# Who issues the experts' down weights: moving 120 weight transfers from SyncE's queue to ScalarE's in a mixture-of-experts kernel

## The chip, the cores and the metric

One core of a Trainium2 chip runs the whole kernel. The metric is the device time of one execution in microseconds (us), lower is better. The engines are TensorE (PE in the profile; its weight loads PEld), VectorE (DVE), ScalarE (ACT), GpSimd (POOL) and SyncE (SP). A "q" behind an engine's name (SPq, ACTq) marks an instruction of its sequencer, such as the issue of a DMA transfer; transfers are carried by 16 DMA engines that all queues share.

## The reference

One layer of a hybrid transformer trunk for 512 tokens of width 1024, in float32. First comes a mixing block (projection, gated MLP, latent attention, output projection), then a mixture of experts, which matters here:

```python
w, eidx = top 8 of 64 experts per token          # sigmoid scores, group limited
for each expert e:
    hg, hu = t @ w_gate[e], t @ w_up[e]          # 1024 -> 256 each
    routed += (silu(hg) * hu * combine[:, e]) @ w_down[e]   # 256 -> 1024
out = x + g2 * (routed + shared_expert(t))
```

Each expert has 3 MB of float32 weights: gate 1 MB, up 1 MB, down 1 MB. With 8 of 64 experts per token an expert gets 64 tokens on average, and the kernel handles up to 128 of them in one block.

## The kernel before

The mixing block, the routing and the shared expert run up to about 350 us of the span; the 64 experts take the rest. The order of every engine's work is written out by hand, with semaphores between the engines. `every_expert` calls each engine's `step(E)` for experts 0 to 3 unrolled (`HEAD = 4`), 4 to 59 in a hardware loop of four experts a turn, and 60 to 63 unrolled again. `E` is the expert, `after(E, d)` the one d later, `num(E)` its number.

**Weights.** SyncE loads an expert's gate and up weights in two halves of the contraction (`w_gu[half]`, two transfers of 512 KB each, gate then up, on one semaphore) and its down weights (`w_d`) in two transfers of 512 KB. All six go into SyncE's one queue, in the order half 0, half 1, then the down weights of the expert before. There are four buffers of each. Before it issues half 0 of E, SyncE waits until PE is done with half 0 of E-4; the same holds for half 1, and for the down weights (`d_mm`).

**ScalarE** rounds the weights to a shorter format (`gu_high`, `d_high`: `gate_up_high` at L1296, `down_high` at L1302), reading them where they landed. `gu_high[half]` and `d_high` have one buffer each. It also rounds the transposed rows (`xeT_high`), the hidden values (`hwT_high`, L1326) and computes the silu.

**VectorE** subtracts the rounded part and leaves the remainder (`gu_low`, `d_low`, `xeT_low`, `hwT_low`; all of them have line L1735, in a helper), forms the hidden product `hw` and copies the result out (`oute`, L1771).

**TensorE** multiplies in three passes (high x high, high x low, low x high; L643 to L645) and one chunk in plain float32 (L938). Its step for E is: transpose the hidden values of E, gate and up of E+1, transpose the rows of E+2 (L928), down of E.

**GpSimd** gathers the rows of each expert from DRAM by index (`xe`, L583) and adds the result into the output by index (`out<-oute`, L589). A scatter is issued only when the one before it has landed. The gather of E+3 stands in GpSimd's order between scatter E-1 and scatter E.

`apart(eng, name)` is one increment of a semaphore that nobody waits for; it stands between a wait and a transfer.

Of the kernel before, what the change touches and what calls it, by code (L numbers as in the profile page):

```python
# [46 lines left out]
def trunk_kernel(nc, a, out):  # L47
# [14 lines left out]
    IN = a["w_in"].shape[2]  # L62
    LAT = IN - 2 * GW
    NE, _, FF = a["w_exp_gate"].shape[1:]
    FC = FF // P
    EG = NE // N_GROUPS
# [12 lines left out]
    with ExitStack() as ctx:  # L79
# [4 lines left out]
        def at(name, kb, shape, dt=F32):  # L84

            return nc.alloc_sbuf_tensor_at(name, shape, dt, offset=base + int(kb * KB))

        def sem(name):
            return ctx.enter_context(nc.semaphore(name))
# [92 lines left out]
        w_d = [at(f"w_d{i}", kb, [P, FC, D]) for i, kb in enumerate(D_AT)]  # L182
# [116 lines left out]
        ld_d = [sem(f"ld_d{i}") for i in range(4)]  # L299
# [14 lines left out]
        def num(E, d=0):  # L314
            m, r = E
            return r + d if m is None else m * 4 + (r + d)

        def fours(E):

            m, r = E  # L320
            return r // 4 + 1 if m is None else m + (r // 4 + 1)

        def after(E, d):
            return E[0], E[1] + d

        def exists(E):
            return E[0] is not None or E[1] < NE

        def first(E):

            return E[0] is None and E[1] == 0

        def unrolled(E, r):

            return E[0] is None and E[1] == r

        def wait(eng, s, value):

            if not isinstance(value, int) or value > 0:
                eng.wait_ge(s, value)  # L340

        apart_sem = {"sp": sem("sp_apart"), "pool": sem("pool_apart")}

        def apart(eng, name):

            eng.sem_inc(apart_sem[name], 1)

        HEAD = 4

        def every_expert(eng, step):  # L350

            for r in range(HEAD):
                step((None, r))
            with eng.Fori(0, (NE - 2 * HEAD) // 4) as m:
                for r in range(4):
                    step((m, HEAD + r))
            for r in range(NE - HEAD, NE):
                step((None, r))

        def extra_blocks(eng, step):  # L360

            eng.wait_ge(list_ok, 2)
            n = eng.value_load(nextra[0:1, 0:1], min_val=0, max_val=MAXX)
            with eng.If(n > 0):
                with eng.Fori(0, n) as i:
                    step(i)
            return n

        def ada_buffer(j):

            n = j - ADA_FIRST
            return n % 3, 32 * (n // 3 + 1) + 16
# [61 lines left out]
        def _(sp):  # L434
            sp.dma_start(cT[:], a["c"].rearrange("b (p c) -> p (b c)", c=C)).then_inc(ld["c"], 16)
            w_in_v = a["w_in"][0].rearrange("(p c) n -> p c n", c=C)
            for n in range(ADA_FIRST):
                s, k0 = divmod(n, 2)
                src = w_ada_v[:, k0 * HK:(k0 + 1) * HK, s * D:(s + 1) * D]
# [9 lines left out]
            for j in range(ADA_FIRST, ADA):  # L449
                i, _ = ada_buffer(j)  # L450
# [33 lines left out]
            def load_gate_up(e, i, half):  # L484

                for m, w in enumerate(("w_exp_gate", "w_exp_up")):
                    src = a[w][0, bass.ds(e, 1)].rearrange("o (p c) n -> p (o c) n", c=C)[:, half * HC:(half + 1) * HC, :]
                    sp.dma_start(w_gu[half][i][:, m], src).then_inc(ld_gu[half][i], 16)  # L488

            def load_down(e, i):  # L490
                src = a["w_exp_down"][0, bass.ds(e, 1)].rearrange("o (p c) n -> p (o c) n", c=FC)
                for j in range(FC):
                    sp.dma_start(w_d[i][:, j], src[:, j]).then_inc(ld_d[i], 16)  # L493

            def down_step(E):
                wait(sp, d_mm, num(E, -3))
                apart(sp, "sp")
                load_down(num(E), E[1] % 4)

            def step(E):  # L500
                if unrolled(E, 3):
                    sp.wait_ge(st_x, 16 * T)
                for half in range(2):
                    wait(sp, (gu_mm0, gu_mm)[half], num(E, -3))
                    apart(sp, "sp")
                    load_gate_up(num(E), E[1] % 4, half)
                if unrolled(E, 0):
                    sp.wait_ge(h2T_tr, 2 * T)
                    sp.wait_ge(st_h2, 16 * T)
                    sp.dma_start(ws_d[:], a["w_sh_down"][0].rearrange("(p c) n -> p c n", c=FC)).then_inc(ld["wsd"], 16)  # L510
                    return
                if unrolled(E, 1):
                    sp.wait_ge(rt_mm, 1)
                down_step(after(E, -1))
                if unrolled(E, 3):
                    sp.wait_ge(sgu_mm, T)

            every_expert(sp, step)
            down_step((None, NE - 1))

            def extra(i):
                e = sp.value_load(list_i[0:1, bass.ds(i, 1)], min_val=0, max_val=NE - 1)
# [6 lines left out]
            n = extra_blocks(sp, extra)  # L529
# [508 lines left out]
        def _(act):  # L1038
# [58 lines left out]
            for t in range(T):  # L1097
                for m, (n0, n1) in enumerate(lat_cuts):
                    i = t * NL + m
# [18 lines left out]
            for high, _, whole in ups:  # L1118
                act.copy(high, whole).then_inc(wup_high_ok, 1)
# [148 lines left out]
            for t in range(T):  # L1268
                if t == 1:
                    std2(T - 1)  # L1270
                for half in range(2):
                    i = 2 * t + half
# [25 lines left out]
            def down_high(i, loads, n):  # L1298
                act.wait_ge(ld_d[i], loads)
                wait(act, d_mm, n)  # L1300
                for m in range(2):
                    act.copy(d_high[:, m], w_d[i][:, m]).then_inc(d_high_ok, 1)  # L1302

            def row_weights(E):
                b = E[1] % 4
                act.wait_ge(ld_xe[b], times(fours(E), 16))
                act.copy(slots[b][:, 1:2], xe[b][:, bass.ds(num(E, D), 1)]).then_inc(w_ok, 1)
# [10 lines left out]
            def silu(i, n, free):  # L1318
                act.wait_ge(gu_mm, n + 1)
                wait(act, hw_ok, free)  # L1320
                act.activation(sgate[i][:], bank[2 + i][:, 0:FF], ACT.Silu).then_inc(silu_ok, 1)

            def hidden_high(n):
                act.wait_ge(hwT_tr, n + 1)
                wait(act, d_mm, n)
                act.copy(hwT_high[:], bank[7][:, 0:FC * P].rearrange("p (j n) -> p j n", j=FC)).then_inc(hwT_high_ok, 1)  # L1326

            def gate_up_high_of(half, E):
                gate_up_high(half, E[1] % 4, times(fours(E), 32), num(E))

            def down_high_of(E):
                down_high(E[1] % 4, times(fours(E), 16 * FC), num(E))

            def rows_high_of(E):
                if not (E[0] is None and E[1] < 2):
                    act.wait_ge(gu_mm, num(E, -1))
                row_weights(E)
                rows_high(E[1] % 2, num(E))
# [38 lines left out]
            def step(E):  # L1377
                E1, E2 = after(E, 1), after(E, 2)
                hidden_high(num(E))
                if exists(E2) and not first(E):  # L1380
                    gate_up_high_of(0, E2)
                if exists(E1):
                    silu(E1[1] % 2, num(E1), num(E1, -1))
                if exists(E2):
                    rows_high_of(E2)
                if exists(E2) and not first(E):
                    gate_up_high_of(1, E2)
                if exists(E1):
                    down_high_of(E1)

            every_expert(act, step)

            def extra(i):
# [489 lines left out]
def times(n, by):  # L1883

    return n * by
# [14 lines left out]
```

## Time and profile before

| | |
|---|---|
| median of 3 runs | 1020.1 us (1018.49 to 1020.48) |
| the profiled execution | 1018.98 us, span 1017.2 us |
| PE busy | 941.7 us, 93% |
| DVE busy | 828.9 us, 81% |
| ACT busy | 599.2 us, 59% |
| POOL busy | 266.0 us, 26% |
| SyncE's hardware queue | 250.66 MB in 72144 packets |
| mean granted TensorE clock | 0.980 |

The busy shares are averages over the whole span. What a change in the expert loop is worth has to be read from the loop, which is not uniform: the first twenty experts, a middle stretch and the last twenty wait for different things. All times below are counted from the start of the span. Durations of a DMA issue are those of the sequencer; the data lands later, and views of a tile give that as "DMA to landing".

### The profile page before, as it was taken

What the parts mean: (1) busy time and instruction counts of PE and PEld (TensorE: products, weight loads), DVE (VectorE), ACT (ScalarE), POOL (GpSimd) and SP (SyncE); (2) the same over time, 40 slices, a digit from 0 to 9 for tenths busy, and PEclk for the clock granted to TensorE, in tenths of its full rate; (3) what the DMA queues carried; (4) which work ended last, traced back from release to release, by engine and by line L of the source; (5) the groups of instructions that cost most, each with busy time, mean ns of one, the idle gap of its engine ahead of it and who ended that gap; (6) DMA issues with size and microseconds to landing.
All of it is one profiled execution on the core that took longest, in us unless ns stands there. A gap on an engine that the chain in (4) does not pass through costs nothing.

```text
span 1017.2 us, 14104 instructions
## 1 busy us (share of the span) xinstructions
PE 941.7 (93%) x4259; PEld 715.0 (70%) x4260; DVE 828.9 (81%) x1286; ACT 599.2 (59%) x1057; POOL 266.0 (26%) x179
## 2 busy tenths in 40 slices
PE   1899999999998989999999999999999999899995
PEld 1654575667896767778888778777777777677763
DVE  4887768455657669999999999998998889898884
ACT  4215354674041447777777777776777567676661
POOL 1000000540003323333442333433242323333312
PEclk9799999999998989999999999999999999999997
DMA  9997200400289679999999999999999999999982
GB/s 348 398 381 263 83 0 21 187 1 12 82 322 365 198 220 379 376 372 364 371 368 373 353 347 363 351 350 346 371 342 319 346 330 362 357 354 357 347 250 31
DMA packets 94256, 288.88 MB, mean 284 GB/s; under 512 B 19432, under 2 KB 19944, under 8 KB 93328
## 3 DMA queue, kind: packets, MB, share of 16 engines
q1 hardware_dynamic: 72144, 250.66, 65.2%
q0 software_dynamic: 19056, 36.89, 15.0%
q10 hardware_dynamic: 3024, 0.94, 0.4%
q8 instruction: 16, 0.26, 0.1%
q14 instruction: 16, 0.13, 0.0%
HBM read 283.02 MB, written 39.98 MB: 318 GB/s over the span
## 4 chain that ended last, share of the span: by engine, by line
PE 49%; DMA 28%; SPq 10%; issue 4%; DVE 4%; ACT 3%; POOL 1%; POOLq 0%; DVEq 0%; ACTq 0%
DMA out<-oute,src_tab 18%; PE bank L643 8%; PE bank L645 8%; PE bank L644 8%; SPq L488 7%; PE bank L682 7%; DMA w_gu<-in_w_exp_up 5%; DMA xe<-h_rows,src_tab 3%; PE bank L738 3%; PE bank L889 3%; SPq L493 2%; PE bank L928 2%; PE bank L938 2%; PE bank L776 1%; DMA x_sb<-in_x 1%
## 5 line engine op out<-in xcount | busy, mean ns | idle before, releaser
L1735 DVE TENSOR_TENSOR gu_low<-w_gu,gu_high 128x1024 fp32r<-128x1024 f32 (+1 forms) x256 | 267.5, 1087 | 25.3 <-ACT gu_high L1296 22.5
L1296 ACT CAST gu_high<-w_gu 128x1024 fp32r<-128x1024 f32 (+1 forms) x256 | 230.0, 953 | 71.4 <-DMA w_gu<-in_w_exp_up 37.3
L589 POOL DMA_INDIRECT out<-oute,src_tab x64 | 124.0, 1937 | 411.2 <-DMA out<-oute,src_tab 281.8
L643 PE MATMUL bank<-gu_high,xeT_high 128*128 128x512 f32 x448 | 182.3, 407 | 6.7 <-DVE xeT_low L1735 6.6
L645 PE MATMUL bank<-gu_high,xeT_low 128*128 128x512 f32 x448 | 176.5, 394 | 0.0
L644 PE MATMUL bank<-gu_low,xeT_high 128*128 128x512 f32 x448 | 176.0, 393 | 0.0
L1302 ACT CAST d_high<-w_d 128x1024 fp32r<-128x1024 f32 x128 | 128.1, 1049 | 51.6 <-DMA w_d<-in_w_exp_down 31.8
L1735 DVE TENSOR_TENSOR d_low<-w_d,d_high 128x1024 fp32r<-128x1024 f32 x128 | 150.7, 1219 | 9.2 <-ACT d_high L1302 9.1
L643 PE MATMUL bank<-d_high,hwT_high 128*128 128x512 f32 x256 | 108.8, 425 | 5.7 <-DVE hwT_low L1735 5.7
L583 POOL DMA_INDIRECT xe<-h_rows,src_tab x64 | 98.3, 1536 | 24.7 <-issue 19.1
L645 PE MATMUL bank<-d_high,hwT_low 128*128 128x512 f32 x256 | 103.4, 404 | 0.0
L643 PEld LDWEIGHTS bank<-gu_high,xeT_high 128*128 128x128 f32 x448 | 84.8, 189 | 25.5 <-issue 7.4
L644 PE MATMUL bank<-d_low,hwT_high 128*128 128x512 f32 x256 | 102.5, 400 | 0.0
L645 PEld LDWEIGHTS bank<-gu_high,xeT_low 128*128 128x128 f32 x448 | 84.3, 188 | 19.7
L928 PEld LDWEIGHTS bank<-ident,xe 128*128 128x128 f32 x512 | 64.7, 190 | 47.1 <-issue 44.9
L644 PEld LDWEIGHTS bank<-gu_low,xeT_high 128*128 128x128 f32 x448 | 84.5, 189 | 16.8
L1771 DVE TENSOR_TENSOR oute<-bank,mod_rows 128x512 f32<-128x512 f32 x128 | 82.1, 683 | 12.2 <-PE bank L645 11.5
L1735 DVE TENSOR_TENSOR xeT_low<-bank,xeT_high 128x512 fp32r<-128x512 f32 (+1 forms) x128 | 73.8, 618 | 21.2 <-ACT xeT_high L1316 20.5
L1316 ACT CAST xeT_high<-bank 128x512 fp32r<-128x512 f32 (+1 forms) x128 | 69.6, 544 | 31.1 <-PE bank L928 31.0
L928 PE MATMUL bank<-ident,xe 128*128 128x128 f32 x512 | 68.6, 277 | 10.5 <-DMA xe<-h_rows,src_tab 10.3
L938 PE MATMUL bank<-w_gu,xeT_raw 128*128 128x512 f32 x128 | 65.3, 592 | 0.0
L643 PEld LDWEIGHTS bank<-d_high,hwT_high 128*128 128x128 f32 x256 | 49.7, 194 | 14.7 <-DVE d_low L1735 4.3
(295 smaller groups left out, 1342.8 us busy)
## 6 DMA issues: line engine op xcount, KB each, us to landing
w_gu<-in_w_exp_gate SPq DMA_DIRECT2D x128, 512.0 KB, 7.4
w_gu<-in_w_exp_up SPq DMA_DIRECT2D x128, 512.0 KB, 18.9
w_d<-in_w_exp_down SPq DMA_DIRECT2D x128, 512.0 KB, 9.7
ada_w<-in_w_ada SPq DMA_DIRECT2D x8, 2048.0 KB
first_w<-in_w_ada SPq DMA_DIRECT2D x3, 2048.0 KB, 22.7
w_out<-in_w_out SPq DMA_DIRECT2D x2, 2048.0 KB, 9.8
w_lat_sb<-in_w_in SPq DMA_DIRECT2D x1, 2688.0 KB, 23.2
x_sb<-in_x SPq DMA_DIRECT2D x1, 2048.0 KB, 13.6
```

The costliest lines, as they stand in the source:

```text
L488: sp.dma_start(w_gu[half][i][:, m], src).then_inc(ld_gu[half][i], 16)
L583: pool.indirect_dma_start(xe[i][:], None, h2_dram, bass.IndirectOffsetOnAxis(ap=rows, axis=0), bounds_check=last_row, oob_is_err=False).th ...
L589: pool.indirect_dma_start(out_rows, bass.IndirectOffsetOnAxis(ap=rows, axis=0), oute[i][:], None, bounds_check=last_row, oob_is_err=False, ...
L643: pe.matmul(dst, xh, wh, start=start, stop=False)
L644: pe.matmul(dst, xh, wl, start=False, stop=False)
L645: return pe.matmul(dst, xl, wh, start=False, stop=stop)
L928: last = pe.transpose(bank[c // 4][:, c % 4 * P:(c % 4 + 1) * P], xe[b][:, c:D:C], ident[:])
L938: last = pe.matmul(bank[2 + i][:], xeT_raw[i][:, half * HC + c, :], w_gu[half][slot][:, :, c, :], start=False, stop=c == HC - 1)
L1296: act.copy(gu_high[half][:, m, 0:SPLIT[half]], w_gu[half][i][:, m, 0:SPLIT[half]]).then_inc(gu_high_ok[half], 1)
L1302: act.copy(d_high[:, m], w_d[i][:, m]).then_inc(d_high_ok, 1)
L1735: return dve.tensor_tensor(low, whole, high.bitcast(F32), ALU.subtract)
L1771: last = dve.tensor_tensor(oute[i][:, cols], bank[4 + m][:], mod[:, GATE2, cols], ALU.mult)
```

## The change

ScalarE now issues the down weights of experts 4 to 63, in its own queue. In its step for E it issues those of E+3, right behind `hidden_high(E)` and ahead of `gate_up_high_of(0, E+2)`. `hidden_high` has already waited for `d_mm` of E-1, the last reader of the buffer, so there is no new wait. SyncE keeps the down weights of experts 0 to 3; those of expert 3 move from its step 4 to the end of its step 3.

```diff
@@ SyncE
-                down_step(after(E, -1))
+                if E[0] is None and E[1] < HEAD:
+                    down_step(after(E, -1))
                 if unrolled(E, 3):
                     sp.wait_ge(sgu_mm, T)
+                    down_step(E)
 
             every_expert(sp, step)
-            down_step((None, NE - 1))
@@ ScalarE
+            def load_down(E):
+
+                i = E[1] % 4
+                src = a["w_exp_down"][0, bass.ds(num(E), 1)].rearrange("o (p c) n -> p (o c) n", c=FC)
+                apart(act, "act")
+                for j in range(FC):
+                    act.dma_start(w_d[i][:, j], src[:, j]).then_inc(ld_d[i], 16)
...
             def step(E):
                 E1, E2 = after(E, 1), after(E, 2)
                 hidden_high(num(E))
+                if exists(after(E, 3)) and not first(E):
+                    load_down(after(E, 3))
                 if exists(E2) and not first(E):
                     gate_up_high_of(0, E2)
```

## Rows read from the trace of the kernel before

**Rows 1.** Windows: us, busy time by engine, PEclk, DMA share, GB/s.

```profile
370.00:372.00 2.00, 2.00 (x8) 1.58 (x7) 0.19 (x1) 0.14 (x1) 0.00 (x0) 0.62 0.03 8
372.00:374.00 2.00, 2.00 (x11) 1.61 (x10) 2.00 (x3) 2.00 (x3) 0.11 (x1) 1.00 0.39 90
...
450.00:545.00 95.00, 94.96 (x446) 75.91 (x445) 93.27 (x120) 72.01 (x119) 38.11 (x20) 1.00 1.01 368
...
820.00:975.00 155.00, 144.99 (x649) 110.83 (x647) 135.55 (x174) 102.23 (x171) 49.98 (x29) 1.00 1.01 351
```

**Rows 2.** Tile oute, three windows: count, duration ns, first and last start us.

```profile
L1771 DVE TENSOR_TENSOR oute<-bank,mod_rows x20: 680/682/690, 451.0 to 538.3; 128x512 f32<-128x512 f32 x20
...
L1771 DVE TENSOR_TENSOR oute<-bank,mod_rows x16: 681/684/689, 624.7 to 694.5; 128x512 f32<-128x512 f32 x16
...
L1771 DVE TENSOR_TENSOR oute<-bank,mod_rows x30: 677/683/689, 820.1 to 971.3; 128x512 f32<-128x512 f32 x30
```

**Rows 3.** Waits from 820 to 975 us: us in total, times, longest.

```profile
ACT d_high L1302 <- DMA w_d<-in_w_exp_down: 28.9, 14, 3.3
ACT gu_high L1296 <- DMA w_gu<-in_w_exp_up: 23.7, 14, 3.4
```

**Rows 4.** DMA issues of the whole span: KB each, median us to landing.

```profile
w_gu<-in_w_exp_gate SPq DMA_DIRECT2D x128, 512.0 KB, 7.4
w_gu<-in_w_exp_up SPq DMA_DIRECT2D x128, 512.0 KB, 18.9
```

**Rows 5.** Timeline of SyncE's queue, early and late: start us, us, what.

```profile
498.52 0.81 SPq L493 DMA_DIRECT2D w_d<-in_w_exp_down  x2
...
955.43 5.37 SPq L488 DMA_DIRECT2D w_gu<-in_w_exp_up  x1
```

**Rows 6.** Timeline of ScalarE and VectorE, around one ScalarE step.

```profile
500.36 0.36 ACT L1326 CAST hwT_high<-bank 128x256 fp32r<-128x256 f32 x1
501.49 2.00 ACT L1296 CAST gu_high<-w_gu 128x1024 fp32r<-128x1024 f32 x2 [0.77 <-PE bank L645]
...
503.06 2.35 DVE L1735 TENSOR_TENSOR gu_low<-w_gu,gu_high 128x1024 fp32r<-128x1024 f32 x2
```

**Rows 7.** Timeline: ScalarE's own DMA issues at 54 us, SyncE's beside them.

```profile
53.79 0.39 ACTq L1082 DMA_DIRECT2D ws_raw<-in_gm_ws  x1
54.21 0.52 ACTq L1095 DMA_DIRECT2D ln_g<-in_gm_ln_g  x1
...
58.70 1.33 ACTq L1095 DMA_DIRECT2D kn_g<-in_k_norm_g  x1
...
51.61 3.21 SPq L454 DMA_DIRECT2D bias<-in_b_ada  x1
```

**Rows 8.** GpSimd from 620 to 700 us: one scatter of the timeline; landing of oute.

```profile
647.96 2.39 POOL L589 DMA_INDIRECT out<-oute,src_tab  x1 [6.66 <-DMA out<-oute,src_tab]
...
DMA to landing us min/median/max: 8.1/9.6/10.4
```

**Rows 9.** Timeline where expert 4's down weights are issued.

```profile
371.93 0.81 SPq L493 DMA_DIRECT2D w_d<-in_w_exp_down  x2
...
373.76 0.36 ACT L1326 CAST hwT_high<-bank 128x256 fp32r<-128x256 f32 x1
```

**Rows 10.** The end: last issues and landings of w_gu and w_d; PE.

```profile
L488 SPq DMA_DIRECT2D w_gu<-in_w_exp_up x1: 2351/2351/2351, 969.3 to 969.3; - x1
DMA to landing us min/median/max: 9.7/14.5/19.4
...
L493 SPq DMA_DIRECT2D w_d<-in_w_exp_down x3: 1002/2298/3250, 972.2 to 976.6; - x3
DMA to landing us min/median/max: 7.9/19.3/19.6
...
996.14 1.02 PE L938 MATMUL bank<-w_gu,xeT_raw 128*128 128x512 f32 x2
```

More of the change, by code:

```diff
@@ L340, in wait @@
                 eng.wait_ge(s, value)
-        apart_sem = {"sp": sem("sp_apart"), "pool": sem("pool_apart")}
+        apart_sem = {"sp": sem("sp_apart"), "pool": sem("pool_apart"), "act": sem("act_apart")}
         def apart(eng, name):
```

## The prediction

> **What bounds the kernel now.** I read the windows first. From 450 us to 975 us PE and the DMA engines are both near full [rows 1], so the page's shares don't say which of them sets the pace. The starts of the output copies do. Two copies make an expert and stand some 0.6 us apart, so the first and the last start of a window give the period: from 450 to 545 us 87.3 us less 0.6 for nine experts, 9.63 us each. In the middle it is (69.8 - 0.6)/7 = 9.89 us, and from 820 to 975 us (151.2 - 0.6)/14 = 10.76 us [rows 2]. PE is busy 94.96 of 95 us in the first stretch: there it sets the pace. In the last it is idle for 10 of 155 us.
>
> What it waits for there is in the waits: ScalarE stands 28.9 us for down weights and 23.7 us for gate and up weights in 14 to 15 experts [rows 3]. So the late experts are bound by the arrival of weights, of both kinds.
>
> Then I read how the weights arrive. Gate and up of a half are issued back to back on one semaphore, the first 16 increments count as the landing of gate, the 32nd as that of up. Medians are 7.4 and 18.9 us [rows 4]. Two equal transfers issued a microsecond apart cannot take 11 us apart if all DMA engines are alike: most of them must be done after 7 us and a few lag. The reader is to see that the weights wait for the lagging ones. The sentence of the Trainium skill beside this: "DMA: Bandwidth & Descriptors", section "Latency and other measured facts", says that two of the sixteen engines are usually slower than the others. The medians agree with it but don't name the engines.
>
> SyncE is blocked by the same thing. Unhindered it issues a pair in 0.81 us; late, one issue takes 5.37 us [rows 5], because its queue is full. That is no bound of its own: a full queue means that the lagging engines have work.
>
> GpSimd is near its limit in the middle. A scatter lands 9.6 us after its issue (median), the next can start only then, and a fresh one starts after 6.66 us of idle that end with that landing [rows 8]. That is a chain of 9.6 us and some tenths beside a period of 9.89 us: the chain carries that stretch, or nearly.
>
> **The change, part by part.**
>
> *Issues on ScalarE.* 60 experts, two transfers each, one semaphore increment. The pair costs 0.81 us on SyncE unhindered [rows 5]; ScalarE's own issues of 256 KB took 0.39 and 0.52 us, so 0.9 us [rows 7]. The upper end is twice 1.33 us, 2.7 us, the slowest kind in ScalarE's own queue, a smaller transfer [rows 7]. I take 0.9. It lies behind `hidden_high`: from its start at 500.36 to the start of the next cast at 501.49 are 1.13 us, in which the sequencer would only wait for PE [rows 6]. So 0.9 us costs nothing; that cover gone, VectorE has 0.5 us more before it notices: the first half of the cast ends at 502.5, VectorE comes to it at 503.06. At 2.7 us VectorE would be 1.0 us late for each expert and the period of the first stretch 10.6 us at most, still below the 10.76 us at which weights arrive late: between 0 (the lagging engines use the time and the weights get a longer lead) and 20 us (1.0 us for each of the first twenty experts).
>
> *What SyncE is rid of.* 120 issues, at 0.4 us each unhindered. SyncE is not waited for as such (above), so 0. Gate and up weights are no longer behind down weights, but the lagging DMA engines have the same bytes to carry: 0 while they are busy.
>
> *Order at the start.* Expert 4's down weights are issued at 371.93 us by SyncE. ScalarE reaches the place behind `hidden_high(1)`, which starts at 373.76 us, so at about 374.1 us [rows 9]. That is 2.2 us later, at a moment when DMA is nearly idle (share 0.03, then 0.39) [rows 1]. From there on the lagging engines never run dry, so 2.2 us of work not done is 2.2 us at the end. Lower bound 0, if the lagging engines have idle time later that takes it up.
>
> *Expert 3's down weights* go out some 4 us earlier, with DMA idle ahead of 372 us in either case: 0.
>
> *Order at the end.* Before, the last to land are down weights of expert 63: issued at 976.6, landed 19.6 later, 996.2 us. The last gate and up weights land at 969.3 + 19.4 = 988.7 us [rows 10]. The new queue has only two to four transfers in it, SyncE's some ten, and the DMA engines serve both; the down weights will land many us early and the last bytes are gate and up of expert 63, at 996.2 us. Behind them stand the casts and remainders of half 1, its ten matmuls, the down of 62, the cast of `d_high` for 63 and its down. The matmuls ended at 996.14 + 1.02 = 997.2 us [rows 10]. After a landing at 996.2 I count the two casts at three quarters of the size of those that take 2.00 us, 1.5 us; the last remainder at three quarters of half of 2.35 us, 0.9 us [rows 6]; nine matmuls at 94.96 / 446 = 0.21 us each [rows 1] and the two plain ones' 1.02 us, 2.9 us: 1001.5 us, thus 4.3 us later. All that follows keeps its distance. Lower bound 0 (the down weights take no priority), upper 7.5 us (996.2 less 988.7).
>
> Sum: 0 + 0 + 2.2 + 4.3 = 6.5 us. The profiled execution took 1018.98 us (span 1017.2), so 1025.5; the median of the runs is 1.1 us above it, so 1026.6. I take 1026, since the lower bounds of both terms are 0.
>
> **The rivals.**
>
> *Scatters and gathers get slower* (slower). Three queues instead of two have work on a lagging engine. Six transfers in 10.76 us and 19.4 us in flight [rows 2, 10] make 10.8 transfers in the queue; spread evenly, each gives a DMA engine 8 of its 128 rows, so 86 rows in 19.4 us, 0.22 us a row on a lagging one. A scatter too has 8 rows for each. If a row of the second queue stands beside each of them, it lands 1.8 us later, 11.4 us after its issue, above the period of every stretch: 0.6 us for each of some 52 experts from 450 to 975 us, 31 us, with the above 1058. At the lower end the two never meet, 0. Against it: the down weights are issued some 2 us ahead of the scatter and may be through before its rows move. It decides once a scatter lands later than the period, in the middle from 0.3 us more on. The Trainium skill has the rule for this, "DMA: Bandwidth & Descriptors", section "Queues, rings and completion order": each DMA engine takes turns between the queues that have work.
>
> *ScalarE is held while SyncE issues* (slower). If an issue had to wait for the other's, ScalarE would stand up to 5.4 us in the late stretch. At 3 us for a pair over 40 experts, less the 1.6 us of cover, 56 us, with the above 1083. Against it: SyncE was in an issue of 3.21 us from 51.61 to 54.82 us, and ScalarE issued two transfers within, in 0.39 and 0.52 us [rows 7]. The Trainium skill speaks for it, "Perfetto Trace Analysis", section "DMA Instruction — HWDGE (DVE, Sync)": one descriptor generator is locked by the issuer, and the other waits. By it the time would be the 1083; the ScalarE rows within SyncE's issue disagree.
>
> *The down weights' lead makes it faster* (the other side). Now a down cast waits 28.9 us of 155, and each transfer of down weights is issued behind four others into a full queue. If the lagging engines are not at their limit but only short of requests when SyncE is blocked, a second queue feeds them. The mechanism has its place from about 700 us, some 27 experts at 10.76 us. If they come down to 10.2 us, that is 15 us less, with the 6.5 about 1012; down to the 9.89 of the middle 23 us, 1003. For it: a DMA share of 1.01 at 351 GB/s late and the same share at 368 GB/s early [rows 1], so the share is no proof of a limit. It decides from 0.25 us an expert. Against it: SyncE's queue is full late, so they have requests.
>
> *No change*: the lag takes up both terms, 1020.
>
> **How the numbers follow.** Likeliest as summed, 0.42, with a range of 1022 to 1032. Scatters 0.14. ScalarE held 0.04. No change 0.15. Faster 0.25. About 0.2%, 2 us, is what can be told from no change. Slower is 0.42 + 0.14 + 0.04 = 0.60, same 0.15, faster 0.25. The range takes 1006 to 1050: out are ScalarE held, half of the scatters (what meets in part is within) and a third of the faster case, 0.19.
>
> **What would show it.** ACTq issues near 0.4 us each; the first cast of `gu_high` still ended by PE in 450 to 545 us, period 9.6 us; waits for w_d gone and those for w_gu about twice as long late; period there 10.7 us; last w_gu landing near 998 us. Wrong if scatters land after 10 us and more in the first stretch, if ACTq issues reach several us, or if the late period falls under 10.5 us.

## The result, and the profile after

The changed kernel takes 1032.0 us, median of 11 runs (1023.45 to 1040.67); the kernel before took 1018.8 us in 11 runs beside them (1013.27 to 1023.87). The ratio is 1.0121, with a 95% interval of 1.0093 to 1.0149: slower by 1.2%. One execution of the changed kernel (1040.67 us) and one of the half split below (1041.06 us) ran in a slower state; they are in the medians and ranges, not in the ratios. The profiled execution took 1035.1 us, its span is 1033.3 us, above the median. Part of that lies ahead of the change: its first output copy starts at 375.8 us, against 371.8 us before. What the change did is read from there on. Its line numbers are 1 to 11 higher than before (`gate_up_high` L1297, `down_high` L1303, the new issue L1311, `oute` L1782).

The tile `oute` over the whole span, first of the kernel before, then of the changed one (count, duration in ns, first and last start):

```profile
L1771 DVE TENSOR_TENSOR oute<-bank,mod_rows x128: 677/683/692, 371.8 to 1010.0; 128x512 f32<-128x512 f32 x128
```

```profile
L1782 DVE TENSOR_TENSOR oute<-bank,mod_rows x128: 679/683/693, 375.8 to 1026.3; 128x512 f32<-128x512 f32 x128
```

From the first copy to the last are 638.2 us before and 650.5 us after. The loop itself is 12.3 us longer, and that is the loss to be explained.

The windows of the changed kernel, as [rows 1] has them before:

```profile
450.00:545.00 95.00, 92.89 (x436) 73.99 (x435) 90.89 (x117) 70.67 (x118) 36.47 (x20) 1.00 1.00 362
620.00:700.00 80.00, 75.68 (x351) 60.02 (x351) 72.01 (x93) 57.23 (x94) 26.93 (x15) 1.00 0.98 338
820.00:975.00 155.00, 142.35 (x644) 112.08 (x642) 135.69 (x173) 105.28 (x173) 47.45 (x28) 0.98 1.00 345
```

PE loses 2.1 us in the first stretch, where it was busy throughout, and the DMA engines move 362 and 345 GB/s where they moved 368 and 351. The largest fall is in the middle: 338 GB/s, against 354 before in the same window. The copies' starts in the same three windows, with the scatters' time to landing behind each:

```profile
L1782 DVE TENSOR_TENSOR oute<-bank,mod_rows x18: 680/683/687, 458.5 to 536.8; 128x512 f32<-128x512 f32 x18
...
DMA to landing us min/median/max: 8.1/8.6/9.9
...
L1782 DVE TENSOR_TENSOR oute<-bank,mod_rows x16: 680/684/687, 623.9 to 698.5; 128x512 f32<-128x512 f32 x16
...
DMA to landing us min/median/max: 8.5/9.0/10.8
...
L1782 DVE TENSOR_TENSOR oute<-bank,mod_rows x28: 681/683/692, 823.4 to 963.1; 128x512 f32<-128x512 f32 x28
...
DMA to landing us min/median/max: 8.2/9.3/11.0
```

By the arithmetic of [rows 2] the periods are (78.3 - 0.6)/8 = 9.71 us, (74.6 - 0.6)/7 = 10.57 us and (139.7 - 0.6)/13 = 10.70 us, where they were 9.63, 9.89 and 10.76. So of these three windows the last has lost nothing and the middle one the most. It was the chain of scatters in [rows 8], yet a scatter there lands after 9.0 us where it took 9.6: it isn't the scatters.

The three windows leave out almost half of the loop. Counted by experts instead, each kernel from its own first copy, the 24 copies of the first twelve experts and the 82 of the first 41, before and then changed:

```profile
L1771 DVE TENSOR_TENSOR oute<-bank,mod_rows x24: 679/682/692, 371.8 to 480.7; 128x512 f32<-128x512 f32 x24
...
L1782 DVE TENSOR_TENSOR oute<-bank,mod_rows x24: 680/682/693, 375.8 to 488.7; 128x512 f32<-128x512 f32 x24
```

```profile
L1771 DVE TENSOR_TENSOR oute<-bank,mod_rows x82: 678/683/692, 371.8 to 765.7; 128x512 f32<-128x512 f32 x82
...
L1782 DVE TENSOR_TENSOR oute<-bank,mod_rows x82: 680/683/693, 375.8 to 779.3; 128x512 f32<-128x512 f32 x82
```

After twelve experts the changed kernel is 4.0 us behind (112.9 against 108.9), after 41 it is 9.6 us behind (403.5 against 393.9), at the end 12.3. A third of the loss thus falls on the first twelve experts, where PE set the pace; there PE's transposes waited 4.4 us for gathered rows, 0.5 before.

The waits from 820 to 975 us, as [rows 3] before:

```profile
DVE xeT_low L1746 <- ACT xeT_high L1325: 14.1, 9, 3.1
PE bank L929 <- DMA xe<-h_rows,src_tab: 12.1, 6, 2.8
ACT gu_high L1297 <- DMA w_gu<-in_w_exp_up: 11.1, 8, 2.5
...
ACT slots L1316 <- DMA xe<-h_rows,src_tab: 7.8, 5, 2.3
```

The wait for down weights (28.9 us) is gone, and that for gate and up weights is halved (11.1, was 23.7). In their place PE and ScalarE wait for gathered rows. Over the whole loop PE waits 30.1 us for rows, 10.3 before.

The DMA issues, as [rows 4]:

```profile
w_gu<-in_w_exp_gate SPq DMA_DIRECT2D x128, 512.0 KB, 7.3
w_gu<-in_w_exp_up SPq DMA_DIRECT2D x128, 512.0 KB, 25.0
w_d<-in_w_exp_down ACTq DMA_DIRECT2D x120, 512.0 KB, 7.8
```

Down weights land 7.8 us after their issue, some 20 us before anyone reads them in the late stretch; up weights take 25.0 us instead of 18.9. The new queue is served at the expense of SyncE's.

### The profile page after: what moved, and what is told of

It is laid out like the page before. It is cut to its first block, busy times and chain, and to the rows that moved or that the text cites. A ratio compares the mean times of both kernels' runs of the same rounds, so it can differ in the third digit from the quotient of the medians.

```text
span 1033.3 us, 14148 instructions
## 1 busy us (share of the span) xinstructions
PE 946.6 (92%) x4259; PEld 722.2 (70%) x4260; DVE 830.0 (80%) x1286; ACT 603.5 (58%) x1057; POOL 271.5 (26%) x179
## 3 DMA queue, kind: packets, MB, share of 16 engines
q0 software_dynamic: 19056, 36.89, 14.8%
## 4 chain that ended last, share of the span: by engine, by line
PE 50%; DMA 33%; DVE 5%; issue 4%; ACT 3%; POOL 2%; SPq 2%; POOLq 0%; DVEq 0%; ACTq 0%
DMA out<-oute,src_tab 12%; DMA xe<-h_rows,src_tab 10%; DMA w_gu<-in_w_exp_up 9%; PE bank L644 8%; PE bank L646 8%; PE bank L645 8%; PE bank L683 6%; PE bank L929 3%; PE bank L739 3%; PE bank L890 3%; POOL out L590 2%; PE bank L939 2%; SPq L488 2%; DVE oute L1782 2%; PE bank L777 2%
## 5 line engine op out<-in xcount | busy, mean ns | idle before, releaser
L1297 ACT CAST gu_high<-w_gu 128x1024 fp32r<-128x1024 f32 (+1 forms) x256 | 229.6, 950 | 72.7 <-PE bank L646 38.0
L1303 ACT CAST d_high<-w_d 128x1024 fp32r<-128x1024 f32 x128 | 128.0, 1048 | 24.6 <-PE bank L646 24.4
L584 POOL DMA_INDIRECT xe<-h_rows,src_tab x64 | 105.3, 1645 | 24.7 <-issue 19.1
L929 PE MATMUL bank<-ident,xe 128*128 128x128 f32 x512 | 71.0, 283 | 30.3 <-DMA xe<-h_rows,src_tab 30.1
L1782 DVE TENSOR_TENSOR oute<-bank,mod_rows 128x512 f32<-128x512 f32 x128 | 82.1, 684 | 12.3 <-PE bank L646 12.3
## 6 DMA issues: line engine op xcount, KB each, us to landing
first_w<-in_w_ada SPq DMA_DIRECT2D x3, 2048.0 KB, 23.1
```

The costliest lines, as they stand in the source:

```text
L584: pool.indirect_dma_start(xe[i][:], None, h2_dram, bass.IndirectOffsetOnAxis(ap=rows, axis=0), bounds_check=last_row, oob_is_err=False).th ...
L929: last = pe.transpose(bank[c // 4][:, c % 4 * P:(c % 4 + 1) * P], xe[b][:, c:D:C], ident[:])
L1297: act.copy(gu_high[half][:, m, 0:SPLIT[half]], w_gu[half][i][:, m, 0:SPLIT[half]]).then_inc(gu_high_ok[half], 1)
L1782: last = dve.tensor_tensor(oute[i][:, cols], bank[4 + m][:], mod[:, GATE2, cols], ALU.mult)
```

## The experiments

Ratios are to the kernel before, run on the same chip in the same job (its medians were 1017.3 to 1019.3 us). "Early rows" moves the gather of a row block one period forward: the gather of E+4 stands where that of E+3 stood.

| kernel | median us | ratio, 95% interval |
|---|---|---|
| changed | 1032.0 | 1.0121 (1.0093 to 1.0149) |
| before, early rows | 1017.3 | 0.9998 (0.9972 to 1.0023) |
| changed, early rows | 1036.3 | 1.0185 (1.0154 to 1.0215) |
| changed, lead of two experts | 1033.1 | 1.0168 (1.0136 to 1.0199) |
| before, tiny transfers on ScalarE | 1023.3 | 1.0076 (1.0048 to 1.0105) |
| changed, issued 5 us later | 1042.5 | 1.0238 (1.0194 to 1.0282) |
| changed, half of the bytes back on SyncE | 1035.0 | 1.0119 (1.0060 to 1.0178) |
| before, no scatters | 985.5 | 0.9660 (0.9615 to 0.9705) |
| changed, no scatters | 988.3 | 0.9689 (0.9644 to 0.9734) |
| changed, issued later, early rows | 1041.3 | 1.0234 (1.0209 to 1.0260) |
| before, plain scatters | 984.1 | 0.9664 (0.9630 to 0.9698) |
| changed, plain scatters | 982.4 | 0.9669 (0.9636 to 0.9702) |
| changed, last four experts in the old order | 1027.6 | 1.0096 (1.0063 to 1.0130) |

### Are late rows the cause? (before and changed, early rows)

```diff
-                g = e + 3
-                if e and g < NE:
-                    pool.wait_ge(xeT_tr, e)
-                    pool.wait_ge(w_ok, e)
+                g = e + 4
+                if g < NE:
+                    pool.wait_ge(xeT_tr, e + 1)
+                    pool.wait_ge(w_ok, e + 1)
```

> The old kernel (down weights on SyncE), but GpSimd issues the gather of expert E+4 where it issued that of E+3, one expert earlier. Theory 'late rows' (the new kernel is slower because gathers land late in a DMA system with a third queue, and TensorE waits for rows): the old kernel waited 10 us for rows in all, so it gains little here, 0 to 8 us, 1011 to 1019 us. Theory 'priority' (down weights are fetched too early at the cost of gate and up weights, whose landing then sets the pace): gathers are not the cause, the old kernel stays within 4 us.

> The new kernel (down weights on ScalarE) with the same early gather. 'Late rows': its 30 us of waits for rows go, and most of the 13 us between the two kernels with them; I expect 1018 to 1023 us and a difference to the old kernel with early gathers of under 5 us. 'Priority': the difference between the two stays at 10 us or more, about 1028 us, with waits for gate and up weights in place of those for rows.

The old kernel doesn't move: 1017.3 us. The changed one gets slower, 1036.3 us. Its waits from 380 to 1000 us:

```profile
ACT gu_high L1297 <- DMA w_gu<-in_w_exp_up: 82.5, 38, 5.0
...
DVE gu_low L1746 <- ACT gu_high L1297: 35.4, 19, 4.2
...
DVE oute L1782 <- DMA out<-oute,src_tab: 26.5, 27, 3.0
```

PE's wait for rows is down to 5.7 us from 30.1, and those for gate and up weights are 82.5 us instead of 29.5, with new ones for scatters. Its windows for the middle and the late stretch show why:

```profile
620.00:700.00 80.00, 74.02 (x335) 56.94 (x334) 69.33 (x89) 53.81 (x91) 24.17 (x16) 1.00 0.97 336
820.00:975.00 155.00, 142.26 (x629) 110.15 (x628) 131.03 (x168) 100.22 (x166) 46.81 (x28) 0.97 0.99 334
```

336 and 334 GB/s; the old kernel with early rows moved 352 in both. Which transfer is waited for is a matter of who comes last; the theory that late rows cause the whole loss falls. For the first twelve experts it holds. The same 24 copies of the changed kernel with early rows:

```profile
L1782 DVE TENSOR_TENSOR oute<-bank,mod_rows x24: 673/682/692, 371.8 to 479.4; 128x512 f32<-128x512 f32 x24
```

107.6 us, and 107.2 in the other changed kernel with early rows below, where the kernel before takes 108.9. The five changed kernels without early rows take 110.8 to 117.9 us. Early rows win back what is lost there, and more is lost later on.

### Do the down weights crowd out the rest by coming too early? (lead of two experts)

```diff
-                if exists(after(E, 3)) and not first(E):
-                    load_down(after(E, 3))
+                if exists(after(E, 2)) and not (E[0] is None and E[1] < 2):
+                    load_down(after(E, 2))
```

> The new kernel with a shorter lead: ScalarE issues the down weights of E+2 instead of E+3 in its step for E. 'Priority': the transfers in flight fall from 18 toward 16, gate and up weights land earlier by some us, and half or more of the loss comes back: 1022 to 1027 us. 'Late rows': the third queue is as busy as before, in the same places relative to the gathers; 1030 to 1034 us.

1033.1 us. Down weights now land 11.6 us ahead of use on average in the late experts instead of 20.6, and nothing is won. A shorter lead isn't worth anything by itself.

### Is it the bytes? (tiny transfers; half of the bytes)

To the kernel before, two transfers of 16 bytes a partition are added on ScalarE's queue at the place of the new issues, with a wait on those of the expert before; no expert's weights move:

```diff
                 hidden_high(num(E))
+                if exists(after(E, 3)) and not first(E):
+                    tiny(after(E, 3))
```

> The old kernel, and ScalarE issues two tiny transfers (16 bytes for each partition, into a scratch tile) in its step, where the new kernel issues the down weights. Theory 'issue time' (ScalarE loses the time of its 120 issues): as slow as the new kernel, 1031 us. 'Late rows' and 'priority': what matters is the bytes in the third queue; within 3 us of the old kernel.

1023.3 us, slower by 0.8% (0.5 to 1.1): 5 us by the medians, 8 by the ratio, so more than the 3 us expected. There is hardly a byte in the third queue, but there are packets. ScalarE's queue before, and then with the tiny transfers:

```profile
q10 hardware_dynamic: 3024, 0.94, 0.4%
...
q10 hardware_dynamic: 20304, 1.19, 1.3%
```

The 17280 packets more (144 for each transfer) took 0.013 x 16 x 1019.1 less 0.004 x 16 x 1017.2 = 147 us of the engines' time, 9 us for each of the 16. With full DMA engines that alone is about the loss. Whether the same packets on SyncE's queue would cost the same was not run, so this run doesn't show a price of the third queue as such. The half split issues `w_d[i][:, 1]` on ScalarE and `w_d[i][:, 0]` on SyncE at its old place:

```diff
-                for j in range(FC):
-                    act.dma_start(w_d[i][:, j], src[:, j]).then_inc(ld_d[i], 16)
+                act.dma_start(w_d[i][:, 1], src[:, 1]).then_inc(ld_d[i], 16)
...
+                down_step(after(E, -1), FC if E[0] is None and E[1] < HEAD else 1)
```

> The new kernel with one of the two down transfers of each expert back on SyncE, in its old place; ScalarE issues the other. 'Turns': the third queue has half the bytes, so about half the loss, 1023 to 1028 us. A theory by which any third queue costs the same (its presence, its issues): as slow as the new kernel, 1030 us or more. A theory by which only the order at the end matters: half of the pair still lands last, so near the old kernel, 1018 to 1021 us.

1035.0 us: by the median and the ratio half of the bytes costs as much as all, but the interval (0.6 to 1.8%) reaches down to half of the loss. The last bytes to land are down weights here, as before, so the new order at the end isn't needed for a loss. The down weights also come just in time as before (their lead is 0.1 us in the late experts), so their early landing isn't needed for the loss.

### Does the place decide? (issued 5 us later, without and with early rows)

```diff
                 if exists(E2):
                     rows_high_of(E2)
+                if exists(after(E, 3)) and not first(E):
+                    load_down(after(E, 3))
                 if exists(E2) and not first(E):
                     gate_up_high_of(1, E2)
```

> The new kernel, but ScalarE issues the down weights of E+3 later in its step, behind the rounding of the rows of E+2, some 5 us later in an expert's period of 10 us. Theory 'turns' (each DMA engine serves a third queue in turn; while down weights move, scatters and gathers move slower, and late the lagging engines always have some, so the whole chain of GpSimd lengthens): the queue is as busy as before, the place shifts the loss little, 1027 to 1034 us. Theory 'collision' (only down weights issued right ahead of the scatter hurt it): the loss is mostly gone, under 1024 us.

> The new kernel with both edits: ScalarE issues the down weights late in its step, and GpSimd gathers one expert earlier. In the run with the late place alone the only long waits were for rows (gathers landed 10 to 11 us after their issue, 2 us later than before), and weights were never waited for. If late gathers were all that was lost, taking them a whole expert earlier makes this kernel as fast as the old one or faster, 1005 to 1018 us. If the DMA engines as a whole carry less with a third queue (334 to 345 GB/s late instead of 351), the wait moves to the weights and the scatters, and it stays at 1028 us or more.

Moved behind `rows_high`, the down weights go out some 2 us behind a gather (here at 502.68 us, the gather at 500.83), while its rows are on the way: 1042.5 us. The landing of the gathers of this kernel from 450 to 545 us, and its longest wait for a transfer from 380 to 1000 us, scatters' own aside:

```profile
DMA to landing us min/median/max: 9.3/10.1/10.6
```

```profile
PE bank L929 <- DMA xe<-h_rows,src_tab: 37.5, 30, 3.3
```

In the kernel before those gathers took 8.2 us (median), 1.9 us less. Nobody in this kernel waits for weights. With early rows as well, the wait for rows is gone and the time stays: 1041.3 us, with 103.0 us of waits for gate and up weights.

### Does the third queue cost anything by itself? (no scatters)

The 64 scatters are left out of both kernels, so that the routed experts' part is missing from the output; the semaphore that counts them is raised in their place.

```diff
-                    scatter(src_tab[:, e:e + 1], e % 2)
+                pool.sem_inc(st_y, 16)
```

> The old kernel without the 64 scatters of the experts' results (left out; a semaphore increment stands in their place). It says how much of the loop is theirs. 'Turns' and the view that lagging DMA engines bound the late experts: without 2.6 us of accumulate packets for each expert on the DMA engines it becomes bound by TensorE, 9.6 to 9.8 us an expert, 970 to 985 us.

> The new kernel without the 64 scatters, in the same way. 'Turns': with no scatter to delay and DMA no longer full, the queue of the down weights makes no difference; within 4 us of the old one without scatters. A theory by which a second hardware queue makes the weights themselves arrive slower: still 8 us or more above it.

985.5 and 988.3 us, intervals overlapping. From first to last copy are 603.5 us (374.7 to 978.2) and 604.7 us (374.6 to 979.3). Their windows from 820 to 975 us, old, then changed:

```profile
820.00:975.00 155.00, 151.20 (x705) 120.91 (x704) 147.23 (x188) 112.10 (x184) 14.70 (x14) 1.00 0.78 283
```

```profile
820.00:975.00 155.00, 151.20 (x703) 120.84 (x702) 147.15 (x188) 112.01 (x184) 14.62 (x14) 0.99 0.78 284
```

PE sets the pace to the end in both, DMA engines have a fifth of their time free, and no engine's busy time differs by more than 0.1 us between the two. ScalarE's 120 issues, SyncE's relief and the start thus cost 1.2 us together in this pair of profiles (2.8 us by the medians), where DMA engines have time to spare.

### Is it the scatters' packets or their bytes? (plain scatters)

The scatters write instead of adding (of a token's experts the last written stands, the sum is left out); bytes and packets stay.

```diff
-                    bounds_check=last_row, oob_is_err=False), compute_op=ALU.add)
+                    bounds_check=last_row, oob_is_err=False))
```

> The old kernel with scatters that write their rows instead of adding them to the output (the sum over experts is left out); same chain in GpSimd's order, same number of rows, shorter packets. If the length of the accumulate packets on the DMA engines is what fills them, most of the 34 us that the scatters cost come back: 985 to 1000 us. If the serial chain of scatters alone costs them: 1010 us or more.

> The new kernel with the same plain scatters. With DMA engines that are not full, the third queue costs little, as without scatters: within 4 us of the old kernel with plain scatters. If the turns between queues cost by themselves, whatever the load, 8 us or more above it.

984.1 and 982.4 us: as fast as without scatters, and the change costs nothing. GpSimd's queue (packets, MB, share of 16 engines) before, then with plain scatters, beside an issue row of that kernel, and then in the old kernel without scatters:

```profile
q0 software_dynamic: 19056, 36.89, 15.0%
```

```profile
q0 software_dynamic: 19056, 36.87, 10.9%
...
w_gu<-in_w_exp_up SPq DMA_DIRECT2D x128, 512.0 KB, 8.3
```

```profile
q0 software_dynamic: 9840, 20.07, 6.8%
```

The same packets take 0.150 x 16 x 1017.2 = 2441 us of the engines' time with addition and 0.109 x 16 x 984.2 = 1716 us without; 0.068 x 16 x 985.9 = 1073 us are left when no scatter runs. So the scatters cost 1368 us with addition and 643 us without, 2.1 times as much, 45 us more for each of the 16 engines. This takes the queue's other packets, the gathers' above all, to cost the same in all three. It makes 1.3 us of adding packets for each expert and engine, half of the 2.6 us that the expectation above for the kernel without scatters took. Without addition the up weights land after 8.3 us instead of 18.9.

Is it the addition, or only that the DMA engines are no longer full? From 450 to 545 and from 620 to 700 us they are full with plain scatters too (share 1.00 or 1.01), and there the third queue lowers no rate: 370 and 374 GB/s without it, 371 and 378 with it. But PE sets the pace in both kernels, and late the share is 0.83 and 0.80. A kernel that waits for weights without any addition was not run.

### Is it the order of the last bytes? (last four experts in the old order)

In the profile of the changed kernel the last bytes to land are gate and up of expert 63, as predicted:

```profile
L488 SPq DMA_DIRECT2D w_gu<-in_w_exp_up x1: 1063/1063/1063, 974.8 to 974.8; - x1
...
DMA to landing us min/median/max: 9.0/18.4/27.7
```

The 27.7 us belong to the up weights: 1002.5 us. Counted from each kernel's first copy the transfers end at 624.4 us before and 626.7 us after, 2.3 us later, and the last expert's first copy follows 13.2 us after that end before, and 23.1 us after. So of the 12.3 us some 10 stand between the last byte and the last copy. That compares different bytes, down weights before and up weights after. Counted by the same transfer it reads the other way: expert 63's last up weights land 616.9 us after the first copy before (988.7 us) and 626.7 after, 9.8 us later, and behind them stand 20.7 and 23.1 us. Of the 9.8 us, 2.3 are the later end of all transfers and 7.5 the new order.

ScalarE issues up to expert 59, SyncE 60 to 63:

```diff
+                if not first(E) and (E[0] is not None or E[1] + 3 < NE - 4):
+                    load_down(after(E, 3))
...
+                if E[0] is None and (E[1] < HEAD or E[1] > NE - 4):
+                    down_step(after(E, -1))
```

> The changed kernel, but the down weights of the last four experts (60 to 63) are issued by SyncE again, behind gate and up of the expert after, as in the kernel before; those of experts 4 to 59 stay with ScalarE. ScalarE's last eight steps are unrolled for it. Theory 'order at the end': in the changed kernel the last bytes are gate and up of expert 63, and 23.1 us of work stand behind them; in the kernel before the last bytes are down weights, and only 13.2 us stand behind them (996.2 to 1009.4 us), gate and up having landed 7.5 us ahead of the end of the transfers. With the old order for the last four the transfers end where they do in the changed kernel and about 13 us of work follow: 7 to 10 us faster than the changed kernel, ratio to the kernel before 1.002 to 1.007. Theory 'only the rate': the DMA engines move less throughout with a third queue, and the order of the last bytes does not matter: ratio 1.009 to 1.013, as the changed kernel. In between, 1.007 to 1.009, both have a part.

1027.6 us, ratio 1.0096 (1.0063 to 1.0130): 4.4 us less than the changed kernel by the medians and 2.5 by the ratios, with overlapping intervals: not the 7 to 10 of the theory, and not told apart from nothing. In its trace (an execution of 1034.2 us), from 976 us on nobody waits for weights any more. The largest wait there, the scatters' own aside:

```profile
DVE oute L1783 <- PE bank L647: 6.6, 2, 4.7
```

There the gate and up weights of the last two experts lay ready 5 to 10 us before their casts, but the engines behind were late already, and 9.6 us for an expert is the pace of their fastest stretch. The last up weights landed 626.0 us after the first copy, as late as in the changed kernel (626.7). Putting the order right at the end alone didn't bring them earlier; that the order matters over the whole stretch in which weights are waited for is argued, no run shows it.

### How much is the rate?

The mean rate from 380 to 975 us, read from one window of each profile, against the end of the transfers and the work behind it (us from the first copy):

| kernel | GB/s | transfers end | from there to the last expert's copy |
|---|---|---|---|
| before | 356 | 624.4 | 13.2 |
| before, early rows | 357 | 621.5 | 13.1 |
| before, tiny transfers | 355 | 626.9 | 12.4 |
| changed | 354 | 626.7 | 23.1 |
| changed, lead of two | 353 | 631.9 | 19.7 |
| changed, early rows | 349 | 634.2 | 21.7 |
| changed, issued later | 349 | 636.4 | 22.2 |
| changed, issued later, early rows | 353 | 632.6 | 20.0 |
| changed, half split | 349 | 636.4 | 17.7 |
| changed, last four | 350 | 633.0 | 19.9 |

Two things stand out. With addition in the scatters, every kernel with megabytes in a third queue moves less (349 to 354 GB/s, was 355 to 357), and its transfers end 2 to 12 us later. And all of them have 4 to 10 us more of work behind the last byte. Each row is one execution, and those of one kernel lie up to 17 us apart, so the split between the two isn't settled for any one kernel.

The later ends have a source in the queue rows of the profiles. The shares of all queues, added and multiplied by the span, say how long each DMA engine's packets took, to 2 us or so: 821 us before, 819 with early rows and 819 in the changed kernel, but 826 to 832 in the six other kernels with down weights in the third queue, for the same bytes; with the tiny transfers, 826. In those six the packets took 5 to 11 us longer, and the transfers end 7.5 to 12 us later. In the changed kernel's own profile they took no longer, and the transfers end 2.3 us later.

## Why the prediction was right or wrong

**The direction** held, and the size was about half: 1026.0 us against 1032.0, 6.5 us against 13.2. That the forecast came this near is in part luck. Of its sum of 6.5 us the 2.2 us at the start weren't there, and the 4.0 us that late rows cost the first twelve experts stood in the sum at nothing; they were left to a rival.

**Issues on ScalarE, 0: right.** The timeline of the changed kernel around one step:

```profile
496.91 1.05 ACT L1303 CAST d_high<-w_d 128x1024 fp32r<-128x1024 f32 x1 [0.22 <-PE bank L646]
497.30 1.00 ACTq L1311 DMA_DIRECT2D w_d<-in_w_exp_down  x2
497.87 1.04 ACT L1303 CAST d_high<-w_d 128x1024 fp32r<-128x1024 f32 x1
498.81 0.36 ACT L1335 CAST hwT_high<-bank 128x256 fp32r<-128x256 f32 x1
499.91 2.00 ACT L1297 CAST gu_high<-w_gu 128x1024 fp32r<-128x1024 f32 x2 [0.73 <-PE bank L646]
```

The first cast of `gu_high` is still ended by PE, as foretold. But the cover is another than the one named: the issues run during the cast of `d_high`, ahead of `hidden_high`, while that cast is still at work. From 820 to 975 us one issue takes 339 to 463 ns, as predicted.

**SyncE's relief, 0: right**, as far as the pair without scatters can show it.

**Order at the start, 2.2 us: wrong, it is 0.3.** The step took ScalarE to reach the place only with `hidden_high(1)`. The sequencer is ahead of its engine, and issues while the cast of `d_high` still runs:

```profile
376.17 0.82 ACTq L1311 DMA_DIRECT2D w_d<-in_w_exp_down  x2
...
377.80 0.37 ACT L1335 CAST hwT_high<-bank 128x256 fp32r<-128x256 f32 x1
```

The issue stands 0.4 us behind the first copy (375.8 us), before it stood 0.1 behind (371.93 and 371.8).

**Order at the end, 4.3 us (0 to 7.5): the mechanism was seen, its size and its place were not.** The up weights of expert 63 landed at 1002.5 us, less the 4.0 us by which this execution began its loop later 998.5, where "near 998" was foretold. What was mis-sized is the work behind: 5.3 us from that landing to the end of the last gate and up matmuls were counted, and they ended at 1013.38 + 1.02 = 1014.4 us, 11.9 us behind it. In the kernel before it was 8.5 us (988.7 to 997.2). The step assumed engines that stand ready when the last byte lands. They were 4 us behind in their own work: the casts of these weights began 4.1 us behind the landing.

```profile
1006.66 1.60 ACT L1297 CAST gu_high<-w_gu 128x768 fp32r<-128x768 f32 x2
```

The run with the old order for the last four won back 2.5 to 4.4 us, near the 4.3 of the term, but not told apart from nothing. The waits for gate and up weights should have doubled late; they halved, because rows came last instead.

**The rival "scatters and gathers get slower" was dismissed too early, and priced at the wrong transfer.** The middle period went from 9.89 to 10.57 us, and the first twelve experts lost 4.0 us, which none of the sum's terms allows for. Scatters weren't it: their medians are 8.6, 9.0 and 9.3 us, no longer than before. Gathers have the same median (8.5 and 8.9 us, was 8.2 and 8.8) and a longer tail, up to 13.4 us from 620 to 700 us where the longest was 9.6. Its price per transfer, 1.8 us, stands beside 1.9 us with the late place, but by luck. It counted eight rows for each DMA engine; the 64 scatters moved 36.89 less 20.07 = 16.82 MB, 0.26 MB each, which are 64 rows of 4 KB, so four for an engine, and gathers move about as many. By its own working that is 0.9 us. And it took the 0.6 us by which 11.4 us exceed the late period for all 52 experts, where the early period of 9.63 us would make it 1.8. The Trainium skill's rule, "DMA: Bandwidth & Descriptors", section "Queues, rings and completion order", that an engine takes turns between queues, agrees with that run. What neither the rival nor the rule has: over the whole loop, removing each wait in turn won nothing back. That the loss is of the DMA engines as a whole, not of one late transfer, follows from this only by argument.

**"ScalarE is held while SyncE issues": wrong, as argued.** SyncE's issues took up to 6.66 us late, ScalarE's never above 0.47 us there, and ten of its 28 late issues lie wholly within one of SyncE's, as here:

```profile
945.33 5.91 SPq L488 DMA_DIRECT2D w_gu<-in_w_exp_up  x1
...
950.78 0.34 ACTq L1311 DMA_DIRECT2D w_d<-in_w_exp_down  x1
```

The lock that the Trainium skill describes ("Perfetto Trace Analysis", section "DMA Instruction — HWDGE (DVE, Sync)") doesn't show between these two queues.

**"The down weights' lead makes it faster": wrong.** Waits of 28.9 us for down weights went and the late period fell by 0.06 us only; the DMA engines' share was a limit after all, as far as scatters add.

**What bounds the kernel.** "A few lagging engines" was half the truth. The up weights' 18.9 us fall to 8.3 when scatters don't add: most of the lag comes and goes with the addition. What is left between gate and up (6.0 and 8.3 us, where it was 7.4 and 18.9) may be slower engines; no view tells the engines apart.

**What stays open.** Why a third queue next to adding scatters lowers the rate by 0.6 to 2%, and why the same bytes then take more packet time, isn't shown. Nor is how the 12.3 us divide between rate, rows and order beyond the first twelve experts. What is shown is a condition: without scatters, and with scatters that don't add, the third queue costs nothing that can be told (2.8 us more and 1.7 us less by the medians, intervals overlapping). Whether the addition itself matters or the slack that its absence leaves is not told apart.

## What to carry to other kernels

Issuing from a second engine is nearly free in issue time and wins nothing when the DMA engines are full; here it delayed what was just in time, gathered rows and gate and up weights, in favour of transfers that nobody waits for. Before moving a transfer between queues, ask which transfers land just in time and in which order they must land over the whole stretch, not only at its end. When DMA engines are the limit, look at the packets' cost and number first: 17280 tiny packets took 9 us of each engine's time, and writing instead of adding took 3.4% off this kernel (the sum would have to be made elsewhere), and no order of queues came near that.

## What the runs showed of the hardware

- A scatter that adds costs 2.1 times the packet time of one that writes the same rows (1368 against 643 us of engine time, worked out above), and the other transfers land later beside it: the up weights after 18.9 against 8.3 us.
- ScalarE issues a 512 KB transfer in 0.34 us (median) while it casts, and also while SyncE stands in an issue of its own that takes 5.91 us.
- Two transfers of 16 bytes a partition for each expert, on a queue of their own, cost 0.8% (0.5 to 1.1); their 17280 packets took 147 us of the DMA engines' time, 9 us for each engine.
